# An eight-core encoder trunk: the attention chain between two retrieval layers cut in halves, bias rows spread by TensorE, and constants issued from other queues

### Which function is being tuned?

```python
def peer_layer(h, w_query, keys_1, keys_2, expert_u, expert_v):   # 8 heads, top 16 of 128 x 128 experts
    q = (xt @ w_query).reshape(B * S, PEER_HEADS, 2, PEER_HALF)
    s1 = jnp.einsum('thd,nd->thn', q[:, :, 0], keys_1)
    s2 = jnp.einsum('thd,nd->thn', q[:, :, 1], keys_2)
    ...  # top 16 of each, of the 256 sums the best 16: idx, and gate = softmax of their scores
    a = jax.nn.gelu(jnp.einsum('td,thkd->thk', xc, expert_u[ic])) * gc
    return jnp.einsum('thk,thkd->td', a, expert_v[ic])
...
x = x + chunk_gmlp(rmsnorm(x, ...), ...);             x = x + peer_layer(rmsnorm(x, ...), ...)
x = x + window_sink_attention(rmsnorm(x, ...), ...);  x = x + peer_layer(rmsnorm(x, ...), ...)
```

### What was edited?

It has seven parts.

1. SP's four small loads at the start become two: `spread_row` (b_s) and `bias_row` go to ACT's queue, and `cols` goes there too, from POOL's. The position mix's weights, the keys and the first gain row go from POOL's queue to SP's, behind chunk 4.
2. `bqkv` is loaded as one row for each half of the partitions and spread to 64 by PE at row 64 (a matrix of ones times the row, into `mid`), copied out by ACT at diagonal 76. The gain of retrieval 1 is loaded as one row during layer 0, spread by PE at row 100, copied out by ACT at diagonal 112.
3. SP issues the two chunks `D_WO` after 126 added rows, not 128.
4. The halo's residual rows (`x1h`) and `x2c` are written in two halves of 256 columns, turned in halves into two banks, and multiplied with the gain in halves; products over k go in the order `PAIRED`, so that the first half serves the first four.
5. Half of the halo's value projection is put ahead of the turning of its keys, the rest stays behind the scores (`halo_values`).
6. The first query of each layer is computed one key table (128 columns) at a time (`first_query`, `first_keys`), with the first table's turning and scores between the second's products.
7. The output's second half is stored from ACT's queue. Of the gMLP, two copies of ACT (`rowsum`) stand ahead of a chunk's split once.

```diff
@@ SyncE
-                    sp.dma_start(bqkv[at, :], qkv_bias[z].partition_broadcast(OWN)).then_inc(sem("attn_loaded"), 16)
+                    sp.dma_start(bqkv[OWN * z:OWN * z + 1, :], qkv_bias[z:z + 1, :]).then_inc(sem("rows_loaded"), 16)
...
+                sp.wait_ge(sem("dot_done0"), HALO_AT + TOPK)
+                sp.dma_start(spread_row[:, :], peer_gain[1:2, :]).then_inc(sem("gain_loaded1"), 16)
...
-            sp.dma_start(spread_row[:, :], b_s).then_inc(sem("bs_loaded"), 16)
-            sp.dma_start(bias_row[:, :], rows[0:1, :]).then_inc(sem("rows_loaded"), 16)
...
-            sp.wait_ge(sem("row_added0"), TOPK * PH)
+            sp.wait_ge(sem("row_added0"), TOPK * PH - 2)
             for i in (D_WO, D_WO + 1, D_Q1, D_Q1 + 1, D_Q1 + 3, D_Q1 + 2):
-                if i == D_Q1 + 3:
+                if i == D_Q1:
+                    sp.wait_ge(sem("row_added0"), TOPK * PH)
...
-            sp.dma_start(gain_b[:, :], peer_gain[1].partition_broadcast(P)).then_inc(sem("gain_loaded1"), 16)
@@ ScalarE, own_attention
+                if v == 76:
+                    for half in range(2):
+                        act.wait_ge(sem("row_spread"), 4 + half + 1)
+                        nc.scalar.copy(bqkv[:, 512 * half:512 * half + 512], mids[half]).then_inc(sem("rows_copied"), 1)
@@ VectorE, attention
-                nc.vector.tensor_copy(x1h, accs[1]).then_inc(sem("x1_halo"), 1)
+                for half in range(2):
+                    at = slice(256 * half, 256 * half + 256)
+                    nc.vector.tensor_copy(x1h[:, at], accs[1][:, at]).then_inc(sem("x1_halo"), 1)
@@ VectorE, first_keys (in place of top_keys, rest_of_keys and candidates of the first round)
+                dve.wait_ge(sem("half_step"), 5 * layer + 5)
+                link(nc.vector.max(topv[:, 0, first], scores[0]))
+                link(nc.vector.match_replace(left[0], topv[:, 0, first], scores[0], LOWEST))
+                link(nc.vector.max(topv[:, 0, second], left[0]))
+                nc.vector.max_index(topi[:, 0, first], topv[:, 0, first], scores[0])
+                nc.vector.max_index(topi[:, 0, second], topv[:, 0, second], left[0])
+                dve.wait_ge(sem("score_mm"), PH * layer + 1)
...
@@ TensorE, own_attention
+                if v == 64:
+                    pe.wait_ge(sem("rows_loaded"), 16 * 3)
+                    pe.wait_ge(sem("dot_done0"), TOPK * (OWN_TURNS[-1] + 1))
...
+                elif v == 100:
+                    pe.wait_ge(sem("rows_copied"), 4)
+                    spread("gain_loaded1", mids)
@@ TensorE, first_query
+                products(0, 0, KT).then_inc(sem("half_step"), 1)
+                products(1, 0, 2)
+                pe.wait_ge(sem("half_step"), step + 2)
+                nc.tensor.transpose(banks[0][:, 2 * P:3 * P], q_rows[0][:, 0:P], ident[:, :]).then_inc(sem("half_step"), 1)
+                products(1, 2, 5)
+                pe.wait_ge(sem("half_step"), step + 4)
+                nc.tensor.matmul(pb[6][:, 0:P], q_turned(layer, 0)[:, 0:P], keysT[:, layer, 0, :],
+                                 start=True, stop=True).then_inc(sem("half_step"), 1)
+                products(1, 5, KT).then_inc(sem("q_mm"), 1)
```

More of the change, by code:

```diff
@@ L750, in attention @@
                     nc.scalar.copy(attn_T[:, z, :, :].rearrange("p b t -> p (b t)"), bank[:, 0:256]).then_inc(sem("attn_T"), 1)
+            act.dma_start(cols[:, :], columns).then_inc(sem("cols_loaded"), 16)
+            act.dma_start(spread_row[:, :], b_s).then_inc(sem("bs_loaded"), 16)
+            act.dma_start(bias_row[:, :], rows[0:1, :]).then_inc(sem("rows_loaded"), 16)
             first_norm()
@@ L1149, in attention @@
                 dve.wait_ge(sem("wo_mm"), 1)
-                nc.vector.tensor_tensor(x2c, x1c, pb[7][:, :], ALU.add).then_inc(sem("x2_ready"), 1)
+                for half in range(2):
+                    at = slice(256 * half, 256 * half + 256)
+                    nc.vector.tensor_tensor(x2c[:, at], x1c[:, at], pb[7][:, at], ALU.add).then_inc(sem("x2_ready"), 1)
             nc.vector.memset(epsilon[:, :], EPS).then_inc(sem("epsilon_ready"), 1)
@@ L1376, in query, with first_query, products @@
                 mm.then_inc(sem("q_rows_tr"), 1)
+            def first_query(layer):
+                n, banks = PH * layer, [pb[4], mids[0]]
+                i, step = (D_Q1 if layer else D_Q0), 5 * layer
+                wait_direct(i)
+                w = direct(i, 512)
+                def products(s, first, last):
+                    for j in range(first, last):
+                        if s == 0 and j % 4 == 0:
+                            pe.wait_ge(sem("x2_T" if layer else "x0_T"), j // 4 + 1)
+                        k = PAIRED[j] if layer else j
+                        x_ = x1T[:, 0, k % 4, k // 4, :] if layer else xT.rearrange("p (k t) -> p k t", k=KT)[:, k, 0:OWN]
+                        for z in range(2):
+                            at = 256 * z + P * s
+                            mm = nc.tensor.matmul(banks[s][OWN * z:OWN * z + OWN, 0:P], x_, w[:, k, at:at + P],
+                                                  start=j == 0, stop=j == KT - 1)
+                    return mm
+                products(0, 0, KT).then_inc(sem("half_step"), 1)
[7 more added lines that the diff above has]
+                products(1, 5, KT).then_inc(sem("q_mm"), 1)
+                pe.wait_ge(sem("q_rows"), n + 1)
+                nc.tensor.transpose(banks[1][:, 2 * P:3 * P], q_rows[0][:, P:2 * P], ident[:, :]).then_inc(sem("q_rows_tr"), 1)
+                pe.wait_ge(sem("q_ready"), n + 1)
+                nc.tensor.matmul(pb[7][:, P:2 * P], q_turned(layer, 0)[:, P:2 * P], keysT[:, layer, 1, :],
+                                 start=True, stop=True).then_inc(sem("score_mm"), 1)
             def score(layer, r):
```

172 lines of the change are left out of this document (109 added, 63 removed).

### What did one profiled run look like?

How to read it: one execution, slowest core, us unless ns; L and a number is a source line. 1 busy time by engine, 2 the same in 40 slices (tenths; PEclk the granted TensorE clock), 3 DMA queues, 4 the chain that set the end, 5 groups by cost and what they waited for, 6 DMA issues and landing times.

```text
span 856.0 us, 8349 instructions; the slowest of 8 cores (841.4 to 856.0 us)
## 1 busy us (share of the span) xinstructions
PE 547.4 (64%) x2855; PEld 222.6 (26%) x2855; DVE 489.6 (57%) x1107; ACT 221.0 (26%) x463; POOL 426.7 (50%) x447
## 2 busy tenths in 40 slices
PE   6999999836674344443343489878871376555666
PEld 2568964413321010100000024212440221000111
DVE  5877997557676777868675510110356566554441
ACT  4756962212220301120121041220330121111110
POOL 7139100266586756555555746453026575635553
PEclk9999999868785555555555589999885685555658
DMA  9999999999999999999999999997999999999997
GB/s 263 332 334 342 332 340 335 330 311 272 329 308 322 320 325 323 330 320 330 324 314 320 329 318 317 313 297 264 319 320 328 327 323 313 305 311 322 304 346 237
DMA packets 64966, 270.65 MB, mean 316 GB/s; under 512 B 7668, under 2 KB 8052, under 8 KB 58652
## 3 DMA queue, kind: packets, MB, share of 16 engines
q0 software_dynamic: 55824, 202.76, 73.3%
q1 hardware_dynamic: 9100, 67.36, 24.0%
HBM read 269.83 MB, written 0.26 MB: 316 GB/s over the span
## 4 chain that ended last, share of the span: by engine, by line
DMA 42%; PE 20%; DVE 14%; issue 8%; POOL 8%; another core or an unknown queue 4%; ACT 3%; DVEq 0%; SPq 0%; POOLq 0%; ACTq 0%
DMA raw<-in_v_table,arena 21%; DMA arena<-in_u_table,arena 14%; DMA arena<-in_v_table,arena 7%; DVE arena L1041 6%; PE mid L1228 4%; POOL arena L494 4%; PE acc L1452 3%; POOL raw L506 2%; PE pair L1242 2%; PE bank L1260 2%; DVE wsp L774 2%; POOL arena L506 2%; PE pair L1370 1%; PE acc L1295 1%
## 5 line engine op out<-in xcount | busy, mean ns | idle before, releaser
L494 POOL DMA_INDIRECT arena<-in_u_table,arena x192 | 187.2, 975 | 266.1 <-DVE arena L985 123.4
L1452 PE MATMUL acc<-raw,arena 128*64 128x512 f32 x424 | 157.1, 835 | 120.6 <-DMA raw<-in_v_table,arena 96.9
L1041 DVE SCALAR_TENSOR_TENSOR arena<-arena,mid 128x1024 f32<-128x1024 f32 x128 | 155.4, 1218 | 88.1 <-DMA arena<-in_u_table,arena 59.1
L1452 PE MATMUL acc<-arena 128*64 128x512 f32 x344 | 131.3, 838 | 100.7 <-DMA arena<-in_v_table,arena 71.7
L506 POOL DMA_INDIRECT raw<-in_v_table,arena x106 | 103.6, 978 | 69.8 <-issue 25.5
L506 POOL DMA_INDIRECT arena<-in_v_table,arena x86 | 82.6, 960 | 45.7 <-issue 27.3
L707 ACT ACTIVATE arena<-arena 128x4 f32<-128x4 f32 x48 | 9.9, 206 | 346.4 <-DVE arena L1041 253.6
L774 DVE TENSOR_TENSOR wsp<-raw,wsp 128x2048 bf16<-128x2048 f32 x36 | 85.8, 2410 | 13.7 <-ACT wsp L540 13.6
L1452 PEld LDWEIGHTS acc<-raw,arena 128*64 128x64 f32 x424 | 32.1, 171 | 236.1 <-issue 194.6
L1041 DVE SCALAR_TENSOR_TENSOR arena<-arena,pair 128x1024 f32<-128x1024 f32 x48 | 58.5, 1218 | 35.0 <-DMA arena<-in_u_table,arena 24.4
L1452 PEld LDWEIGHTS acc<-arena 128*64 128x64 f32 x344 | 26.8, 171 | 193.3 <-issue 181.0
(11 more groups left out here) (273 smaller groups left out, 621.6 us busy)
## 6 DMA issues: line engine op xcount, KB each, us to landing
raw<-in_stream SPq DMA_DIRECT2D x38, 1024.0 KB, 15.7
raw<-in_stream SPq DMA_DIRECT2D x6, 2048.0 KB, 19.2
wsp<-in_stream SPq DMA_DIRECT2D x5, 2048.0 KB, 26.3
arena<-in_u_table,arena POOLq DMA_INDIRECT x192
raw<-in_stream SPq DMA_DIRECT2D x4, 512.0 KB, 8.6
raw<-in_v_table,arena POOLq DMA_INDIRECT x106
arena<-in_v_table,arena POOLq DMA_INDIRECT x86
xres<-in_x_main SPq DMA_DIRECT2D x1, 512.0 KB, 5.5
```

The lines of the kernel that those rows point to most:

```text
L494: pool.indirect_dma_start(u_rows[g % U_RING], None, u_tables[layer], bass.IndirectOffsetOnAxis(ap=expert[:, r, k:k + 1], axis=0)) \
L1041: nc.vector.scalar_tensor_tensor(u_rows[g % U_RING], u_rows[g % U_RING], 1.0, x_, ALU.mult, ALU.mult, accum_out=dots[:, r, k:k + 1]).then_ ...
L1452: mm = nc.tensor.matmul(acc_[OWN * half:OWN * half + OWN, :], diag[v % DIAGS], v_row(layer, v)[:, 512 * half:512 * half + 512], start=laye ...
```

### How long did it take before?

| | us |
|---|---|
| runs shown | 863.91, 866.90, 867.49 (median 866.9) |
| the profiled execution | 857.74 |
| its slowest core (core 5), first to last instruction | 856.0 |
| the other cores | 841.4 to 852.3 |
| stages of core 5: gMLP, retrieval 0, attention and first query, retrieval 1 | 0 to 150, 150 to 596, 596 to 635, 635 to 852 |
| busy on core 5: PE, DVE, POOL, ACT | 547.4, 489.6, 426.7, 221.0 |
| moved by DMA on core 5 | 270.65 MB, 316 GB/s over the span |

### What happened to the run time?

Run time stayed within half a per cent, down by 0.49%.

The changed kernel takes 861.66 us (median of 23 runs), the kernel before on the same chip 866.44 us (23 runs): ratio 0.9951, 95% interval 0.9927 to 0.9974, which is 4.2 us (2.3 to 6.3) of 866.4. Forecast were 860.1 us in a range of 852 to 868, and a gain of 6.7 us.

The account below looks back on a forecast made before the run. The prediction took the kernel to be bound by its bytes plus DMA idle time. Its terms, 0.9 + 1.6 + 3.5 + 0.7 = 6.7 us, gave 860.1 us against the median of 866.9, with a range of 852 to 868.

Parts of the forecast that it names:

- What bounds the kernel: Whole kernel: time is that of its bytes plus the time in which the DMA engines have nothing to do.
- Start, 0.9 us: Kernel start: two rows go to ACT's queue, so weights and later DMA work move 0.94 us earlier; ends 0 and 1.9.
- Bias rows, 1.6 us: Load of bqkv: two 4 KB rows replace two 256 KB broadcasts, 0.52 MB at 320 GB/s; ends 0 and 3.3.
- The lower end, cheap repeated reads: Bias load: gain of 0 if 64 reads of one row cost the DMA engines little.
- The price of the spreads, 0: Rows 64 and 100: 6 to 8 us of PE, covered by 20.7 us of waits; without cover up to 8.
- The stretch between the layers, 3.5 us: Halo copy to first gather of retrieval 1: DMA side gains 4.2 us, chain 2.8; 3.5 taken, ends 1.5 and 4.2.
- The chain. It has to follow: Halo copy to first gather of retrieval 1: shorter by 2.8 us (1.5 to 4), or the gap returns at its end.
- The value products, up to 1.2 us: Halo attention: four of eight products in PE's wait for the halo's keys let the second turning start 0.5 us earlier.
- slower, by PE's clock: Projection by W_o and first query: halved steps leave PE at 1.2 GHz, costing 7.1 and 2.7 us; 3.8 slower, chance 0.08.
- The first keys: First query: one table's half goes ahead by 1.5 us, the second's scores come 0.4 to 0.5 later: gain 1.0.
- the gap is lent, not lost: Between the layers: neighbour cores use a gap's bandwidth, so closing it returns less; total gain 3.4 us, 863.5, chance 0.27.
- End, 0.7 us: Output store: two issues taking 1.43 us go from two queues at once, saving 0.7 us.

Follow-up runs that it names:

- the added products: The changed kernel with six more 128x128 PE products, read by nothing, behind the halo's value products: 856.73 us, ratio 0.9964 to the kernel before.
- the broadcasts' run: The kernel before with the qkv bias broadcast repeated four times more in retrieval 0, 2.10 MB in all: 877.05 us, ratio 1.0085.
- the changed kernel again: The changed kernel without an edit, run a second time as a standard beside three variants: 857.61 us against 860.00 for the kernel before, ratio 0.9954.

### Why was the prediction right, and where it was wrong?

**What bounds the kernel: right for the bytes.** Bytes added in the stream cost 3.0 to 3.6 us per MB, whether they are plain or repeated rows. That time without work counts in full beside them is not shown: with the added products the two gaps are 1.29 and 3.17 us, in the changed kernel beside it 1.71 and 5.00, and the times are the same.

**Start, 0.9 us: open.** The first weights moved by 0.94 us as forecast; the time shows 0.5 +- 1.1.

**Bias rows, 1.6 us: right within the error.** 2.2 +- 0.7 were measured by undoing it. The lower end, cheap repeated reads, is excluded by the broadcasts' run.

**The price of the spreads, 0: nothing speaks against it.** In the 120 us that end 8 us ahead of the halo's copy the DMA engines stand idle for about 2 us before and after. No run takes the spreads out.

**The stretch between the layers, 3.5 us: wrong, and this is the term that was mis-sized.** Its DMA side came as predicted: the gap at the copy shrank by 2.6 us. The step that failed is "The chain. It has to follow", with 2.8 us. Measured are 0.5 us on average (38.33 to 37.84), and so the gap came back at the chain's end, as the text had said it would if the chain did not follow. Three things went into it:

- The value products, up to 1.2 us, were priced from core 5, where they took 6.08 us at a low clock. On core 4 they took 3.67 and nobody waited for them. At full clock the whole change takes the chain from 37.8 or 37.9 us (cores 4 and 6 before) to 36.5 or 36.7 (core 6 of the changed kernel again, core 5 after), that is 1.2 to 1.4 us, not 2.8.
- Moving half of them opened 2.2 us of idle TensorE, and behind it the clock fell on several cores. The run with six added products shows this alone: 38.16 to 36.48 us. In the time it shows nothing (0.1 +- 0.5 us). The rival "slower, by PE's clock" had the mechanism, though not the place (it looked at the halved steps of the query) nor the size (at most 1.3 us on the projection, 8.36 for 7.09 on core 1 of the changed kernel again, not 7.1); and its argument against itself, that "the values fill its wait", was the mistake. They fill one wait and open the next. Its sum was off as well: data at 644.2 against 638.9 are 5.3 us, which less the other terms (3.2) make it 2.1 us slower, not 3.8.
- The first keys gave 0.58 us, not 1.0, on the chain (one core of each of two profiles, both at full clock).

The halved copies of the halo rows and of x2c, priced at 0.3 us each, were not tested alone.

Undoing parts gives for this stretch about 0.7 us (D_WO) and a share of the 2.0 us of the first query. The gain row's 0.52 MB was not tested alone; since 0.79 MB behind the chunks cost next to nothing in the changed kernel, its removal can have given little there.

**The rival "the gap is lent, not lost": near in the number, open in the mechanism.** It had 863.5 us; measured are 861.7, half-way to the forecast. Its term for the bias (0.8) is refuted by the broadcasts' run. For its idea for the gap speaks the kernel with added products: 1.7 us less chain, 1.5 us more in layer 1, at a rate 0.6% lower; against it stand the three profiles in which the stage behind a shorter chain was no longer. Core 2 of the changed kernel shows the other side, as core 7 did before:

```profile
590.00:594.00 4.00, 3.73 (x42) 3.06 (x42) 1.81 (x9) 0.79 (x4) 0.00 (x0) 1.00 0.94 401
594.00:598.00 4.00, 2.75 (x42) 1.71 (x41) 2.03 (x8) 2.02 (x4) 0.00 (x0) 1.00 1.01 322
```

While core 3 is at its own gap (copy at 592.81), core 2 moves 401 GB/s, and then 322. That puts the two cores side by side as if their spans began together, which the traces don't show. The Trainium skill (DMA: Bandwidth & Descriptors, Measured) has two cores share one memory domain and each get about half of it while both stream; the trace agrees in kind, with these two rates. By them the return would be only 79 / 322, a quarter of the gap, so that it would not account for 1.5 of 1.7 us.

**End, 0.7 us: half.** From the issue to the end of the span it went from 3.81 to 3.44 us, 0.4.

**The sum.** Start 0.5, bias 2.2, D_WO 0.7, query 2.0 and end 0.4, taken one by one, make 5.8 +- 1.5 us beside the 4.0 to 4.2 measured. The parts are not all known well enough for a balance; the large one is not where it was forecast.

### What carries over to other kernels?

Before you price a step on the path by one core's rows, look at the granted clock of that stretch and read the same rows on a core at the other level: 6.08 and 3.67 us were the same products, and only the first were on the path. When you move work of an engine into one of its waits, ask what the engine does at the place that it left: a new wait of 2 us cost the chain more than the old one (38.16 against 36.64 us), though no run shows it in the time. And when loads are issued earlier ahead of a chain, the gap between them and the chain's result only moves unless the chain gets shorter as well.

### What was not expected of the hardware?

In every one of the fourteen profiles ScalarE stands still for 8 to 16 us, one to three times a core between 170 and 240 us, on cores of one die only (eleven times all four of them). On core 1 after, TensorE waits 9.61 us for ScalarE's copy meanwhile. The wait's end is put down to no instruction of this core:

```profile
227.88 0.37 ACT L658 COPY arena<-pair 128x256 f32<-128x256 f32 x1 [12.12 <-remote]
```

The DMA engines of the same core in that stretch, as windows (share and GB/s stand last):

```profile
225.00:230.00 5.00, 1.69 (x8) 0.99 (x10) 0.00 (x0) 1.32 (x3) 0.00 (x0) 0.50 1.02 410
230.00:235.00 5.00, 4.97 (x30) 2.60 (x26) 4.01 (x16) 1.98 (x6) 1.70 (x1) 0.62 0.07 27
```

With the broadcasts behind them in the queue the DMA engines work through it (0.1 us without work between 200 and 260 us, mean of eight cores, with the bias broadcast back); with single rows they run dry, up to 10.8 us on this core and 1.4 to 3.2 us as a mean in the kernels with rows. What holds ScalarE was not found. Undoing the rows removed the hole and not the time, so the hole's price is unknown too; it may be part of why the parts add up to more than the whole.
